# Stacking the rounded part and the rest of the tokens as one 512-column moving operand in 272 weight chunks of a split fp32 kernel

### Which function is being tuned?

```python
# layer 1
h = rms_norm(x, g_mix);   x_gate, x_rec = columns of h @ w_in          # 'gate', 'rec'
c = centred_depthwise_conv(x_rec, conv_w, conv_b)
y_lru = gelu(x_gate) * (rg_lru(c, forward) + rg_lru(c, backward))
h = rms_norm(x, g_ffn)
act = gelu(h @ u_emb.T)                                                # 'u0'..'u7'
x = x + (G * act) @ v_emb       # G: gates of the chosen experts, zero elsewhere; 'v0'..'v7'
# layer 2
g = sigmoid(h @ w_gate + b_gate)                                       # 'g0', 'g1'
x = x + (g[0] * (o_a @ w_o_mla) + g[1] * (o_b @ w_o_dil)) @ w_o        # 'ya', 'yb'
gt, up = split(rms_norm(x) @ w_gate_up)                                # 'gu0', 'gu1'
return x + (silu(gt) * up) @ w_down                                    # 'down0', 'down1'
```

### What was edited?

In 272 chunks of the "cols" form (`rec`, `gate`, all `u`, `g0`, `ya`, `g1`, `gu0`, `gu1`; not `pq` and `yb`) the rounded part and the rest of the tokens lie side by side in memory. `w_hi` of a tile then stands once and 512 columns move past it; `w_lo` stands once and 256 columns move. The bank holds two halves, 128 x 512, that have still to be added: ScalarE copies the second half to SBUF, and VectorE adds the first half to that copy. What ScalarE did on the bank (GELU, sigmoid, SiLU) it does after that on SBUF, in groups of four products for `u` and `g1`. A bank comes free after VectorE's addition. The convolution takes two more VectorE instructions per product, and `ya` and the up half of `gu` one more.

```diff
--- before.py
+++ after.py
@@ -145,6 +145,13 @@
 FREED = count_products()
 N_CHUNKS = len(STREAM)
 
+STACKED = {"rec", "gate", "g0", "ya", "g1", *(f"u{p}" for p in range(PARTS)), "gu0", "gu1"}
+HALF = {}
+for _s, _j in STREAM:
+    if _s in STACKED:
+        for _n in range(_j * GEMMS[_s].per, (_j + 1) * GEMMS[_s].per):
+            HALF[_s, _n] = len(HALF) + 1
+
 X_ADD = {}
 for _i, _s in enumerate(["out1", "out0"] + [f"v{p}" for p in range(PARTS)] + ["o", "down0", "down1"]):
     X_ADD[_s] = 2 * 4 * _i
...
@@ -274,8 +283,8 @@
         PH0 = WR + 64 * KB
         xn = at("xn", SCR, [P, NB, D])
         g_row = at("g_row", SCR + 16 * KB, [P, D])
-        h_hi = at("h_hi", HHL, [P, KT, S], F32R)
-        h_lo = at("h_lo", HHL + 16 * KB, [P, KT, S], F32R)
+        h = at("h", HHL, [P, KT, 2, S], F32R)
+        h_hi, h_lo = h[:, :, 0, :], h[:, :, 1, :]
         w_raw = [at(f"w_raw{i}", WR + 8 * KB * i, [P, WCH]) for i in range(N_RAW)]
         w_hi = [at(f"w_hi{i}", WR + 8 * KB * (N_RAW + i), [P, WCH], F32R) for i in range(N_SPLIT)]
         w_lo = [at(f"w_lo{i}", WR + 8 * KB * (N_RAW + N_SPLIT + i), [P, WCH], F32R) for i in range(N_SPLIT)]
@@ -306,6 +315,7 @@
         k_cols = at("k_cols", o + 22 * KB, [P, NKV, S])
         s_buf = [at(f"s_buf{b}", a, [P, 4, S]) for b, a in enumerate((o + 26 * KB, SCR + 16 * KB))]
         pt_buf = [at(f"pt_buf{b}", a, [P, 4, 2, P]) for b, a in enumerate((o + 30 * KB, SCR + 20 * KB))]
+        rec_sum = [at(f"rec_sum{i}", o + 50 * KB + KB * i, [P, S]) for i in range(2)]
         rope_tmp = [at(f"rope_tmp{i}", o + 50 * KB + 2 * KB * i, [P, 8, 64]) for i in range(2)]
         c_cols = at("c_cols", o + 34 * KB, [P, LT, S])
         h_sum = at("h_sum", o + 42 * KB, [P, LT, S])
...
@@ -378,8 +388,10 @@
         od_hi = at("od_hi", PA + 32 * KB, [P, H2, S], F32R)
         od_lo = at("od_lo", PA + 40 * KB, [P, H2, S], F32R)
         g1_cols = at("g1_cols", SCR + 8 * KB, [P, KT, S])
+        ya_tmp = [at(f"ya_tmp{i}", PA + 48 * KB + KB * i, [P, S]) for i in range(2)]
         hid_hi = at("hid_hi", PA, [P, FF_PARTS[0], S], F32R)
         hid_lo = at("hid_lo", PA + 24 * KB, [P, FF_PARTS[0], S], F32R)
+        up_tmp = [at(f"up_tmp{i}", PA + 52 * KB + KB * i, [P, S]) for i in range(2)]
         g_tmp = [at(f"silu_tmp{i}", PA + 48 * KB + KB * i, [P, S]) for i in range(4)]
 
         def columns_of_rows(n):
@@ -463,6 +475,24 @@
                     a = ((n % g.per) * g.tiles + t) * P
                     last = three(psum[g.bank[n]][:, 0:S], (hi[:, a:a + P], lo[:, a:a + P]),
                                  (a_hi[:, t, :], a_lo[:, t, :]), t == 0, t == g.tiles - 1)
+                last.then_inc(mm, 1)
+
+            def stacked_product(name, n, a, ready, drained):
+
+
+                g = GEMMS[name]
+                i = g.chunk[n // g.per]
+                hi, lo = w_hi[i % N_SPLIT], w_lo[i % N_SPLIT]
+                open_bank(g.bank[n], drained)
+                e.wait_ge(w_lo_in, i + 1)
+                for t in range(g.tiles):
+                    if n == 0 and t % 4 == 0:
+                        e.wait_ge(*ready[t // 4])
+                    cut = ((n % g.per) * g.tiles + t) * P
+                    both = a[:, t, :, :].rearrange("p a s -> p (a s)")
+                    e.matmul(psum[g.bank[n]][:], hi[:, cut:cut + P], both, start=t == 0, stop=False)
+                    last = e.matmul(psum[g.bank[n]][:, 0:S], lo[:, cut:cut + P], a[:, t, 0, :],
+                                    start=False, stop=t == g.tiles - 1)
                 last.then_inc(mm, 1)
 
             def turn(bank, tiles):
@@ -585,7 +615,7 @@
             norm_to_columns(0)
             side.add(recurrence(), delay=4)
             for n in range(LT):
-                cols_product("rec", n, h_hi, h_lo, h_groups(0), (conv, n + 1))
+                stacked_product("rec", n, h, h_groups(0), (conv, n + 1))
                 side.step()
 
             def qkv_drained(n, b):
...
@@ -691,7 +721,7 @@
 
             def u_products(p):
                 for n in range(PT):
-                    cols_product(f"u{p}", n, h_hi, h_lo, h_groups(1), (u_act, PT * p + n + 1))
+                    stacked_product(f"u{p}", n, h, h_groups(1), (u_sum, PT * p + n + 1))
                     side.step()
 
             def v_products(p):
...
@@ -849,7 +879,7 @@
             for part, tiles in enumerate(FF_PARTS):
                 for n in range(2 * tiles):
                     i = i0 + n // 2
-                    cols_product(f"gu{part}", n, h_hi, h_lo, h_groups(3), (gu_mul, i + 1) if n % 2 else (silu_in, i + 1))
+                    stacked_product(f"gu{part}", n, h, h_groups(3), (gu_mul, i + 1) if n % 2 else (silu_sum, i + 1))
                 ready = [(ff_lo, i0 + min(4 * g + 4, tiles)) for g in range((tiles + 3) // 4)]
                 for j in range(tiles):
                     rows_chunk(f"down{part}", j, hid_hi, hid_lo, ready,
@@ -878,6 +908,11 @@
 
             def bank_of(name, key):
                 return psum[GEMMS[name].bank[key]]
+
+            def half_of(dst, name, n):
+
+                e.wait_ge(mm, GEMMS[name].filled[n])
+                return e.activation(dst, bank_of(name, n)[:, S:2 * S], ACT.Copy)
 
             def copy_bank(dst, bank, tiles):
                 return e.activation(dst, psum[bank][:, 0:tiles * P].rearrange("p (k q) -> p k q", q=P), ACT.Copy)
@@ -1016,9 +1051,9 @@
             side.add(recurrence(), delay=4)
             for n in range(LT):
                 ahead("rec", n)
-                e.wait_ge(mm, GEMMS["rec"].filled[n])
-                e.activation(c_cols[:, n, :], bank_of("rec", n)[:, 0:S], ACT.Identity, bias=col("conv_b", n),
-                             scale=col("conv_w", 2 * LT + n)).then_inc(conv0, 1)
+                if n >= 2:
+                    e.wait_ge(conv, n - 1)
+                half_of(rec_sum[n % 2][:], "rec", n).then_inc(half_in, 1)
                 side.step()
             for j in range(12):
                 ahead("qkv", j)
@@ -1039,10 +1074,9 @@
             side.add(flip_q(1), delay=1)
             for n in range(LT):
                 ahead("gate", n)
-                e.wait_ge(mm, GEMMS["gate"].filled[n])
                 if n == 0:
                     e.wait_ge(q_rope, 4)
-                e.activation(gate_c[:, n, :], bank_of("gate", n)[:, 0:S], ACT.Copy).then_inc(gate_in, 1)
+                half_of(gate_c[:, n, :], "gate", n).then_inc(half_in, 1)
                 side.step()
             e.wait_ge(gate_in, LT)
             e.activation(gate_c[:], gate_c[:], ACT.Gelu_apprx_tanh).then_inc(gelu_in, 1)
@@ -1150,12 +1184,15 @@
                     gate_hi(gated, 0)
                 for n in range(PT):
                     ahead(f"u{p}", n)
-                    e.wait_ge(mm, GEMMS[f"u{p}"].filled[n])
                     if p == 1 and n == PT // 2:
                         e.wait_ge(picked_in, 2)
                     if p >= 2 and n % 4 == 0:
                         e.wait_ge(hid_lo_in, 4 * (p - 2) + n // 4 + 1)
-                    e.activation(acts[p % 2][:, n, :], bank_of(f"u{p}", n)[:, 0:S], ACT.Gelu_apprx_tanh).then_inc(u_act, 1)
+                    half_of(acts[p % 2][:, n, :], f"u{p}", n).then_inc(half_in, 1)
+                    if n % 4 == 3:
+                        t4 = slice(n - 3, n + 1)
+                        e.wait_ge(u_sum, PT * p + n + 1)
+                        e.activation(acts[p % 2][:, t4, :], acts[p % 2][:, t4, :], ACT.Gelu_apprx_tanh).then_inc(u_act, 1)
                     side.step()
                     if gated is not None and n % 4 == 3 and n < 12:
                         gate_hi(gated, n // 4 + 1)
@@ -1323,17 +1360,20 @@
             side.add(dil_flips(), rate=2)
             for n in range(KT):
                 ahead("g0", n)
-                e.wait_ge(mm, GEMMS["g0"].filled[n])
                 if n == 0:
                     e.wait_ge(cflip_mm, 16)
                 if n == 8:
                     e.wait_ge(cflip_mm, 20)
-                e.activation(g_cols[:, n, :], bank_of("g0", n)[:, 0:S], ACT.Identity, bias=col("b_gate_2", n)).then_inc(g0_in, 1)
+                e.wait_ge(mm, GEMMS["g0"].filled[n])
+                e.activation(g_cols[:, n, :], bank_of("g0", n)[:, S:2 * S], ACT.Identity, bias=col("b_gate_2", n)).then_inc(half_in, 1)
                 side.step()
             e.wait_ge(g0_in, KT)
             e.activation(g_cols[:], g_cols[:], ACT.Sigmoid).then_inc(g0_sig, 1)
             for n in range(KT):
                 ahead("ya", n // 2)
+                if n >= 2:
+                    e.wait_ge(ya_mul, n - 1)
+                half_of(ya_tmp[n % 2][:], "ya", n).then_inc(half_in, 1)
                 side.step()
             side.finish()
             for b in range(NB):
@@ -1343,7 +1383,11 @@
             for n in range(KT):
                 ahead("g1", n)
                 e.wait_ge(mm, GEMMS["g1"].filled[n])
-                e.activation(g1_cols[:, n, :], bank_of("g1", n)[:, 0:S], ACT.Sigmoid, bias=col("b_gate_2", KT + n)).then_inc(g1_in, 1)
```

(74 more changed lines are left out.)

### What did one profiled run look like?

One profiled execution on the slowest core, in us unless ns is written; L12 is line 12 of the kernel. 1 busy time (PEld: TensorE's weight loads), 2 busy tenths in 40 slices (PEclk: granted clock), 3 DMA queues, 4 the chain that ended last, 5 costly groups with the idle time before them and its releaser, 6 DMA issues.

```text
span 3488.2 us, 50059 instructions
## 1 busy us (share of the span) xinstructions
PE 3361.9 (96%) x21920; PEld 3081.1 (88%) x21920; DVE 1954.4 (56%) x2165; ACT 1439.0 (41%) x1545; POOL 194.6 (6%) x238
## 2 busy tenths in 40 slices
PE   7897999989999999999999999999999999999999
PEld 6686899989898989898987878789998899989997
DVE  5776589975454545454555555545445544444444
ACT  4654444444343434343433444544434433333332
POOL 0000004760000000000000001000000000000000
PEclk8998999999999999999999999999999999999999
DMA  5433444665556555656555553434445455555554
GB/s 197 157 115 127 157 159 169 208 227 197 213 181 217 182 217 183 216 182 217 191 195 212 186 176 139 169 127 151 175 174 200 157 184 183 189 193 183 181 192 169
DMA packets 103402, 632.21 MB, mean 181 GB/s; under 512 B 9872, under 2 KB 26896, under 8 KB 30608
## 3 DMA queue, kind: packets, MB, share of 16 engines
q1 hardware_dynamic: 103184, 629.00, 51.1%
HBM read 610.08 MB, written 18.87 MB: 180 GB/s over the span
## 4 chain that ended last, share of the span: by engine, by line
PE 88%; DVE 6%; ACT 3%; issue 1%; DMA 1%; POOL 0%; POOLq 0%; SPq 0%; DVEq 0%; ACTq 0%
PE bank L428 28%; PE bank L429 28%; PE bank L430 28%; DVE w_lo L1396 2%; ACT w_hi L873 1%; PE bank L665 1%; PE bank L471 1%; DMA g_part<-expert_gates 1%; PE bank L555 1%; DVE lru_half L1489 1%; DVE hot L1768 1%; DVE acts L1806 0%; DVE xn L1425 0%; PE bank L494 0%; POOL small L2071 0%
## 5 line engine op out<-in xcount | busy, mean ns | idle before, releaser
L1396 DVE TENSOR_TENSOR w_lo<-w_raw,w_hi 128x2048 fp32r<-128x2048 f32 (+1 forms) x552 | 1262.9, 2289 | 1159.1 <-ACT w_hi L873 1159.0
L873 ACT ACTIVATE w_hi<-w_raw 128x2048 fp32r<-128x2048 f32 (+1 forms) x552 | 1052.0, 1907 | 677.3 <-PE bank L430 537.1
L428 PE MATMUL bank<-h_hi,w_hi 128*128 128x256 f32 x4480 | 1279.1, 286 | 13.6 <-ACT acts L1158 8.7
L429 PE MATMUL bank<-h_lo,w_hi 128*128 128x256 f32 x4480 | 1271.7, 284 | 0.0
L430 PE MATMUL bank<-h_hi,w_lo 128*128 128x256 f32 x4480 | 1271.4, 284 | 0.0
L428 PEld LDWEIGHTS bank<-h_hi,w_hi 128*128 128x128 f32 x4480 | 864.7, 193 | 14.8 <-ACT acts L1158 8.9
L429 PEld LDWEIGHTS bank<-h_lo,w_hi 128*128 128x128 f32 x4480 | 864.6, 193 | 0.5
L430 PEld LDWEIGHTS bank<-h_hi,w_lo 128*128 128x128 f32 x4480 | 863.9, 193 | 0.0
L428 PE MATMUL bank<-w_hi,hid_e_hi 128*128 128x512 f32 x896 | 349.5, 390 | 5.1 <-DVE w_lo L1396 5.1
L430 PE MATMUL bank<-w_hi,hid_e_lo 128*128 128x512 f32 x896 | 349.3, 390 | 0.0
L429 PE MATMUL bank<-w_lo,hid_e_hi 128*128 128x512 f32 x896 | 349.3, 390 | 0.0
(11 more groups left out here) (261 smaller groups left out, 2693.5 us busy)
## 6 DMA issues: line engine op xcount, KB each, us to landing
w_raw<-in_u_cols SPq DMA_DIRECT2D x128, 1024.0 KB, 4.8
w_raw<-in_v_rows SPq DMA_DIRECT2D x128, 1024.0 KB, 4.8
w_raw<-in_w_gu SPq DMA_DIRECT2D x88, 1024.0 KB, 4.8
w_raw<-in_w_down SPq DMA_DIRECT2D x44, 1024.0 KB, 4.8
w_raw<-in_w_gate SPq DMA_DIRECT2D x40, 1024.0 KB, 4.8
w_raw<-in_w_dil SPq DMA_DIRECT2D x24, 1024.0 KB, 4.8
w_raw<-in_w_out SPq DMA_DIRECT2D x16, 1024.0 KB, 4.8
w_raw<-in_w_pq SPq DMA_DIRECT2D x16, 1024.0 KB, 4.9
```

What stands on the lines that cost most here:

```text
L428: e.matmul(ps, st[0], mv[0], start=first, stop=False)
L429: e.matmul(ps, st[0], mv[1], start=False, stop=False)
L873: e.activation(w_hi[i % N_SPLIT][:, 0:n], w_raw[i % N_RAW][:, 0:n], ACT.Copy).then_inc(w_hi_in, 1)
L1396: e.tensor_tensor(w_lo[s][:, 0:n], w_raw[i % N_RAW][:, 0:n], w_hi[s][:, 0:n].bitcast(F32), ALU.subtract).then_inc(w_lo_in, 1)
```

### How fast was the old version?

| | |
|---|---|
| median of 3 runs | 3484.5 us (3483.28 to 3490.54) |
| the profiled execution | 3490.03 us, span 3488.2 us |
| PE (matmul) busy | 3361.9 us, 96% |
| PE weight load busy | 3081.1 us, 88% |
| VectorE busy | 1954.4 us, 56% |
| ScalarE busy | 1439.0 us, 41% |
| DMA engines, mean busy share | 51.1% for the main queue, 180 GB/s read |
| chain that ended last | PE 88%, VectorE 6%, ScalarE 3%, DMA 1% |
| granted TensorE clock, mean | 0.982 |

### What was predicted before the run?

TensorE was taken to bound the kernel almost everywhere the change acts. From 3484.5 us, minus 56 (TensorE), plus 4 (saving lost), 9 (VectorE) and 5 (drains, first stage) gave 3446.5; predicted 3447 us, 3427 to 3479 in 8 of 10 cases.

### Faster or slower?

About level: a run takes 0.48% less time than it did.

| | before | after |
|---|---|---|
| median | 3484.5 us | 3469.1 us (3465.8 to 3474.8, 6 runs) |
| ratio to before | | 0.9952, 95% interval 0.9941 to 0.9963 |
| span of the profiled execution | 3488.2 us | 3467.6 us |

A forecast was written before the change was run, and what follows sets the result against it.

The forecast's parts named there:

- TensorE bounds the kernel nearly everywhere: Where the change acts, TensorE sets the time almost everywhere: busy 100.00 of 100.00 us in u3, 88% of the chain.
- A tile goes from 0.360 to 0.347 us, 56 us in 4352 tiles: In all 272 chunks, two 256-column matmuls in one cost about 0.013 us less per tile, about 56 us of TensorE time.
- The additions hide in idle time outside u0 and u1: In u2 to u7, g0, ya, g1 and gate-up, ScalarE copies (0.38 us) and VectorE additions (0.42 us) fit in idle time.
- Beside the top-k VectorE costs 9 us and TensorE's gain there is lost: In some 21 chunks of u0 and u1, VectorE adds 9 us (0.45 each) and TensorE's 4 us saving is lost.
- In-order waits could make it slower, 3510 us: In u0, u1 and gate-up, ScalarE and VectorE waits delay w_lo beyond TensorE's gain: about 3510 us; chance of slower 0.11.
- Five us for starts and drains: Longer drains at stage ends, and the first stage, where TensorE at times waits for weights, add 5 us.

### Why the prediction had the direction right and the size too large

The forecast was 3447 us, 38 us faster; measured were 3469.1 us, 15.4 us faster (ratio 0.9952, 0.9941 to 0.9963), and 20.7 us between the two profiled spans. The main cause of the gain is TensorE: with two matmuls and two weight loads per tile instead of three, a tile took 353 ns instead of 360 in most stages that it bounds and 347 ns in some. The main causes of its smallness are that the 512-column matmul beside a 256-column one mostly takes longer than among its like, and that the 32 additions beside the top-k and the gate building gave 12 to 14 us back.

**TensorE bounds the kernel nearly everywhere: right.** It was busy 96% of the span before and after, and its share of the chain that ended last went from 88 to 87%.

**A tile goes from 0.360 to 0.347 us, 56 us in 4352 tiles: the step that failed.** The spacing of 512-column matmuls (227 ns) had been read where only such matmuls run, that of 256-column ones (120 ns) where only those run, and the two were added. Alternating, three tiles took 1060 ns in u3 to u7 and in gate-up part 1: 353.3 ns a tile, half of the forecast gain of 13 ns. The five u parts became 1.7 us shorter each where 3.3 were forecast, and gate-up part 1 4.3 us shorter where 8.3 were. In gate-up part 0, in `ya` and in most of u2 the tile did take 347 ns; gate-up part 0 gained 10.2 us, as forecast (9.9). That the mixture costs time, and not the operand, was shown by the order alone: with eight 512-column matmuls in a row and then eight of 256 columns they came down to 227 ns within the run, a u part took 89.4 us instead of 90.4 and the kernel 0.9929 of the time before (0.9913 to 0.9946); in pairs, a u part took 89.2 us and the kernel 0.9915 (0.9899 to 0.9932). What sets 347 or 353 ns is open. It isn't the stage: with the additions in u0 and u1 left out, gate-up part 0 ran its unchanged instructions at 353 ns and took 271.5 us instead of 266.5, and three more kernels took 271.4 us there. It isn't a fixed cost per change of length: with half of the changes a u part was shorter than with an eighth of them. The granted clock was 1.00 in the windows of u3 and of the gate-up parts that were looked at.

The Trainium skill (TensorE: Matmul & The Clock Gate, section "Back-to-back issue gap") gives the gap of an isolated matmul at the full clock as N/2.4 + 2.5 ns, and says that in a stream of weight loads and matmuls both set the spacing. By the formula 512 columns take 216 ns and 256 take 109, so one matmul less would save 2.5 ns a tile, an estimate of 11 us in all. The trace has 227 and 120 ns among their like, and 7 or 13 ns saved a tile; the measurement decides.

**The additions hide in idle time outside u0 and u1: right where it was looked at.** In the window from 965 to 1045 us (u3) VectorE went from 40.77 to 49.12 of 80 us and TensorE stayed busy throughout.

**Beside the top-k VectorE costs 9 us and TensorE's gain there is lost: right in kind, too small.** The forecast had counted 21 of the 32 chunks of u0 and u1 at 0.45 us each. The stretch from pq to u2 grew by 10.7 us where the terms of the forecast gave 3.4, and u0 and u1 alone by 13.0. With u0 and u1 put back to three matmuls and no addition the stretch took 461.5 us instead of 473.3; with the stacked matmuls kept and the halves never added, 459.7. So the additions cost 13.6 us there, 14.0 by u0 and u1 alone. They were not paid evenly. The first ten cost next to nothing. At the eleventh product TensorE waits for VectorE's first gate tiles, 6.13 us instead of 2.86 without the additions, and 3.2 us were lost. Sixteen more cost 3.5 us. The last five cost 7.1 us, where 2.1 us of additions stood behind 5.8 us of waiting. An addition of the same size that waits for nothing, put into the kernel without additions, cost 10.7 us in u0 and u1: its 13.4 us of busy time are enough for most of the loss up to the last five products, where it cost 1.4. The granted clock explains little: during TensorE's long wait it fell to 1.2 GHz (0.50 in the window from 568.5 to 575.1 us), and the 16 small matmuls that followed the wait took 3.40 us, where the next 16 took 2.15 us at 1.00. TensorE's gain there was nearly nothing: without additions the whole stretch was 2.9 us shorter than before, where its 48 chunks could have given 9.9.

That VectorE's addition takes 0.42 us was right (median 424 ns in the trace). The Trainium skill (VectorE: DVE Perf Modes, section "The TRN2 errata — SBUF-src ops pay a fixed extra latency per instruction") gives (N + 151)/0.96 ns for an fp32 addition of two tensors, an estimate of 424 ns at N = 256; the trace agrees, also where one operand lies in a bank.

**In-order waits could make it slower, 3510 us: the kernel was not slower, but the waits were there and cost time.** The forecast had named them as the way to a slower kernel, but its sum had no term for them. In the last products of u1 VectorE stood 1.34 us before each addition, until TensorE's product was done and its half copied, and only then went on to the gate building, for which TensorE waits. These products came 10.64 us apart; with the addition put behind the side step they came 9.1 to 9.2 us apart, and the last five cost 2.5 us instead of 7.1 beyond the kernel without additions. That gain was lost again: the same kernel fell back 4 us on earlier products, where ScalarE drained late, and the stretch took 472.7 us instead of 473.3. Why ScalarE was late there is open.

**Five us for starts and drains:** 2.3 us were found outside the named stretches; 1.6 us of them are `yb`, which takes 50.9 us instead of 49.4.

### What carries over to other kernels?

The spacing of a matmul belongs to the stream it was read in. Where a change mixes two lengths, take the sum of their spacings as the best case, and try the order: in pairs the same instructions were clearly faster here. Before adding a small instruction per product, look for the stretches in which its engine is full or in which a chain of engines runs in turn: in the first it cost most of its duration, in the second, where it had to wait for its product, three times as much. A partial conversion (here all but 32 chunks: 0.9916 of the time before) can be better than a whole one (0.9952).

### What did the runs show of the hardware that was not expected?

Matmuls of 512 and 256 columns in alternation at the full clock ran in steady patterns: 230 and 117 ns (347 a tile), 231, 113, 232 and 118 ns (also 347 a tile, in `ya` of the changed kernel), or a cycle of three tiles with 241, 236, 232 ns and 120, 113, 118 ns (353.3 a tile). Where TensorE had no other work a stage kept its pattern, and which one it was differed between kernels in a stage whose own instructions were the same (266.5 or 271.5 us). After a run of eight 256-column matmuls the 512-column ones took 235, 235, 228, 233 and 231 ns before they settled at 226 to 227. What carries this from one matmul to the next, these traces do not show.
